# Turning the prompt attention's weights by DMA instead of TensorE and ScalarE

## The edit

The four transposes on TensorE, their PSUM bank and ScalarE's copy go. The sync engine issues one DMA transpose a pair, from `pbs` to one of two buffers `pts`, with two semaphores `a_dt`. VectorE's scaling of pair s waits for the transpose of pair s - 2, and the transpose of pair s for the products of pair s - 2. `output` is now done for each pair, in the odd slot two pairs behind the logits. The 64 transposes stand in the sync engine's program ahead of the stores of keys, values and cache windows.

```diff
--- before.py
+++ after.py
@@ -188,7 +188,8 @@
 
         attnT = qT
         sbs = [at(KB(137) + i * 2048, [512], F32) for i in range(3)]
-        pts = at(KB(143), [2, 2, 2 * 128], BF16).rearrange("p b u (k t) -> p b u k t", k=2)
+
+        pts = [at(KB(143) + i * 1024, [4, 128], BF16) for i in range(2)]
         pbs = [at(10304 + i * 1024, [2, 256], BF16) for i in range(2)]
         pq = [at(12352 + i * 256, [128], BF16) for i in range(2)]
         hm_b = at(12864, [128], BF16)
@@ -267,7 +268,9 @@
         p_cc, p_ch, a_cc, a_t1, v_hal, v_u, v_s1, v_s2, v_a, v_uo = (sem("cv_" + n) for n in ("cc", "ch", "ac", "t1", "hal", "u", "s1", "s2", "a", "uo"))
         v_cst = sem("v_cst")
         st_cst, st_kvo, st_win = sem("st_cst"), sem("st_kvo"), sem("st_win")
-        p_l, v_t, v_m, a_e, v_r, v_n, p_t, a_p, p_o, a_o = (sem("at_" + n) for n in ("l", "t", "m", "e", "r", "n", "pt", "p", "po", "o"))
+        p_l, v_t, v_m, a_e, v_r, v_n, p_o, a_o = (sem("at_" + n) for n in ("l", "t", "m", "e", "r", "n", "po", "o"))
+
+        a_dt = [sem(f"at_dt{i}") for i in range(2)]
         ld_k, ld_v = sem("ld_k"), [sem(f"ld_v{i}") for i in range(NVB)]
         sp_b, sv_k, sv_t, sv_m, sv_p, sv_o, sa_e, sv_r, sv_n = (sem("sm_" + n) for n in ("b", "k", "t", "m", "p", "o", "e", "r", "n"))
         a_mg, v_mg = sem("a_mg"), sem("v_mg")
@@ -400,6 +403,12 @@
 
             e.wait_ge(n_xb, 6)
             e.dma_start(out=sct[0:32], in_=sc).then_inc(c_sc, 16)
+
+            for p in range(NP):
+                e.wait_ge(v_n, 2 * p + 2)
+                if p >= 2:
+                    e.wait_ge(p_o, p - 1)
+                e.dma_start_transpose(out=pts[p % 2], in_=pbs[p % 2].rearrange("p u k -> p (u k)")).then_inc(a_dt[p % 2], 16)
             e.wait_ge(a_kvo, 1)
             e.dma_start(out=knp_out, in_=kvo[0][:, 0:256]).then_inc(st_kvo, 16)
             e.dma_start(out=vnp_out, in_=kvo[0][:, 256:512]).then_inc(st_kvo, 16)
@@ -719,29 +728,17 @@
                         ins = e.matmul(bk[:, u, 1:128], lhsT=ident_b, rhs=hm_b[:, 0:127], start=False, stop=(u == 1))
                 ins.then_inc(p_l, 1)
 
-            def turn(s):
-                e.wait_ge(v_n, 2 * s + 2)
-                if s >= 2 and s % 2 == 0:
-                    e.wait_ge(a_p, s // 2)
-                elif s == 0:
-                    e.wait_ge(a_kvo, 2)
+            def output(s):
+                m, blk, i = att_pair(s)
+                if s == 0:
                     e.wait_ge(v_v, 10)
-                for u in range(2):
-                    for kk in range(2):
-                        c0 = (s % 2) * 512 + (u * 2 + kk) * 128
-                        ins = e.transpose(out=bank16(5)[:, c0:c0 + 128], in_=pbs[s % 2][:, u, kk * 128:(kk + 1) * 128], identity=ident_b)
-                ins.then_inc(p_t, 1)
-
-            def output(q):
-                e.wait_ge(a_p, q + 1)
-                if q >= 2 and q % 2 == 0:
-                    e.wait_ge(a_o, q // 2)
-                for b2 in range(2):
-                    m, blk, i = att_pair(2 * q + b2)
-                    c0 = (q % 2) * 256 + b2 * 128
-                    for n, (u, kk) in enumerate(((0, 0), (0, 1), (1, 0), (1, 1))):
-                        ins = e.matmul(bank(6)[:, c0:c0 + 128], lhsT=vz[:, blk + kk, i, u, :], rhs=pts[:, b2, u, kk, :],
-                                       start=(n == 0), stop=(n == 3))
+                if s >= 4 and s % 4 == 0:
+                    e.wait_ge(a_o, s // 4)
+                e.wait_ge(a_dt[s % 2], 16 * (s // 2 + 1))
+                c0 = s % 4 * 128
+                for n, (u, kk) in enumerate(((0, 0), (0, 1), (1, 0), (1, 1))):
+                    ins = e.matmul(bank(6)[:, c0:c0 + 128], lhsT=vz[:, blk + kk, i, u, :], rhs=pts[s % 2][:, 2 * u + kk, :],
+                                   start=(n == 0), stop=(n == 3))
                 ins.then_inc(p_o, 1)
 
             def sample(v):
@@ -794,11 +791,9 @@
                 if t % 2 == 0:
                     if s < NP:
                         logits(s)
+                else:
                     if 0 <= s - 2 < NP:
-                        turn(s - 2)
-                else:
-                    if s % 2 == 1 and 0 <= (s - 3) // 2 < NP // 2:
-                        output((s - 3) // 2)
+                        output(s - 2)
                     if 0 <= s - S0 < NSEQ + 4:
                         sample(s - S0)
                 if t < NQS:
@@ -1024,14 +1019,8 @@
                     e.activation(out=sb, in_=sb, func=AF.Exp, bias=stat[:, st + u:st + u + 1],
                                  accum_out=stat[:, st + 2 + u:st + 3 + u]).then_inc(a_e, 1)
 
-            def turned(q):
-                e.wait_ge(p_t, 2 * q + 2)
-                if q >= 1:
-                    e.wait_ge(p_o, q)
-                e.activation(out=pts.rearrange("p b u k t -> p (b u k t)"), in_=bank16(5), func=AF.Identity).then_inc(a_p, 1)
-
             def output(r):
-                e.wait_ge(p_o, 2 * r + 2)
+                e.wait_ge(p_o, 4 * r + 4)
                 m, b0 = r // 2, r % 2 * 512
                 e.activation(out=attnT[:, m, b0:b0 + 512], in_=bank(6), func=AF.Identity).then_inc(a_o, 1)
 
@@ -1051,8 +1040,6 @@
                         queries(1 + t // 5, t % 5 // 2 - 1)
                     elif t % 5 == 0 and t >= 5:
                         queries(t // 5, 2)
-                if t % 2 == 0 and s % 2 == 1 and 0 <= (s - 3) // 2 < NP // 2:
-                    turned((s - 3) // 2)
                 if t >= NQS:
                     conv((t - NQS) // 13, (t - NQS) % 13)
                 if t % 2 == 0:
@@ -1333,7 +1320,7 @@
                 st = 32 + s % 3 * 4
                 e.wait_ge(v_r, s + 1)
                 if s >= 2:
-                    e.wait_ge(p_t, s - 1)
+                    e.wait_ge(a_dt[s % 2], 16 * (s // 2))
                 for u in range(2):
                     e.tensor_scalar(out=pbs[s % 2][:, u, 1:256], in0=sbs[s % 3][:, u * 256 + 1:(u + 1) * 256],
                                     scalar1=stat[:, st + 2 + u:st + 3 + u], scalar2=None, op0=ALU.mult).then_inc(v_n, 1)
@@ -1383,7 +1370,7 @@
                 if t >= NQS:
                     conv((t - NQS) // 13, (t - NQS) % 13)
 
-            e.wait_ge(p_o, NP // 2)
+            e.wait_ge(p_o, NP)
             for n in range(4):
                 rows, dst = (2, cst_p) if n < 2 else (32, cst_s)
                 e.wait_ge(p_st, 2 + n // 2)
```

## The program it belongs to

```python
def window_attend(q, k, v, dist, valid, rel_bias, sinks):
    s = jnp.einsum('...qhgd,...shd->...hgqs', q, k).astype(jnp.float32) * (HEAD_DIM ** -0.5)
    ...
    s = jnp.where(valid, s + bias, -jnp.inf)
    sink = sinks.astype(jnp.float32).reshape(N_KV_HEADS, GROUP, 1, 1)
    m = jnp.maximum(jnp.max(s, axis=-1, keepdims=True), sink)
    p = jnp.exp(s - m)
    p = p / (jnp.sum(p, axis=-1, keepdims=True) + jnp.exp(sink - m))
    return jnp.einsum('...hgqs,...shd->...qhgd', p.astype(v.dtype), v)

def decoder_layer(x, conv_prev, k_win, v_win, rel_bias, w_in, w_conv, w_conv_out, sinks,
                  w_attn_out, w_o, g_mix, g_ffn, w_gate, w_up, w_down):
    xn = rms_norm(x, g_mix)
    z = xn @ w_in
    # split into b_gate, c_gate, h_conv, q, k, v, gate_c, gate_a
    u = c_gate * h_conv
    conv_out, conv_state = short_conv(u, conv_prev, w_conv)
    y_conv = (b_gate * conv_out) @ w_conv_out
    ...
    y_attn = attn @ w_attn_out
    merged = jax.nn.sigmoid(gate_c) * y_conv + jax.nn.sigmoid(gate_a) * y_attn
    h = x + merged @ w_o
    hn = rms_norm(h, g_ffn)
    h = h + (jax.nn.silu(hn @ w_gate) * (hn @ w_up)) @ w_down
    return h, conv_state, k_state, v_state
```

## Where the time went without the edit

| | |
|---|---|
| time before, median of 3 runs | 1958.02 us (1957.59 to 1960.28) |
| profiled execution, its own time | 1957.14 us |
| its span (slowest core; all 1942.7 to 1955.6) | 1955.6 us |
| TensorE busy | 1923.4 us (98%) |
| VectorE, ScalarE, GpSimd busy | 734.6, 371.8, 175.5 us |
| granted TensorE clock, mean of each core | 0.995 to 0.999 |
| the chain that ended last | TensorE 94%, DMA 4% |
| DMA queue of GpSimd, of sync | 46.6%, 5.7% of 16 engines' span |

### Its profile

The page is one execution under the profiler, slowest core; times in us unless marked ns, Lnnn a source line. Parts: engine busy times, 40 slices in busy tenths (PEclk is TensorE's granted clock), DMA queues, the critical chain, the costliest instruction groups (busy, mean ns, idle before and its releaser), DMA issues.

```text
span 1955.6 us, 31273 instructions; the slowest of 8 cores (1942.7 to 1955.6 us)
## 1 busy us (share of the span) xinstructions
PE 1923.4 (98%) x12272; PEld 1001.7 (51%) x12272; DVE 734.6 (38%) x1416; ACT 371.8 (19%) x871; POOL 175.5 (9%) x201
## 2 busy tenths in 40 slices
PE   7999999999999999999999999999999999999998
PEld 6655565545555555345554545454545454544443
DVE  4446788622222222135115151515151424333236
ACT  3455555411111111123110000010000000000023
POOL 1221320100000010000010000000000000001000
PEclk9999999999999999999999999999999999999999
DMA  8993543635555574927084453535354553626324
GB/s 178 183 163 46 74 55 53 84 50 66 65 66 65 65 108 77 268 32 99 22 129 66 65 79 51 87 44 86 44 86 54 76 71 60 85 46 88 52 63 166
DMA packets 210169, 162.14 MB, mean 83 GB/s; under 512 B 15525, under 2 KB 194407, under 8 KB 206249
## 3 DMA queue, kind: packets, MB, share of 16 engines
q0 software_dynamic: 200448, 123.74, 46.6%
q1 hardware_dynamic: 9578, 36.39, 5.7%
HBM read 273.75 MB, written 14.03 MB: 147 GB/s over the span
## 4 chain that ended last, share of the span: by engine, by line
PE 94%; DMA 4%; ACT 1%; issue 1%; DVE 0%; DVEq 0%; SPq 0%; ACTq 0%; POOL 0%; POOLq 0%
PE psum L561 80%; PE psum L658 11%; DMA arena<-w_o 2%; DMA arena<-w_in 2%; DMA arena<-x_ext 1%; PE psum L743 1%; PE psum L715 1%; PE psum L732 1%; PE psum L870 0%; PE psum L631 0%; ACT arena L1031 0%; DVE arena L1500 0%; ACT arena L943 0%; PE psum L787 0%; PE psum L769 0%
## 5 line engine op out<-in xcount | busy, mean ns | idle before, releaser
L561 PE MATMUL psum<-arena 128*128 128x512 bf16 (+3 forms) x9488 | 1605.8, 332 | 11.4 <-ACT arena L949 6.7
L561 PEld LDWEIGHTS psum<-arena 128*128 128x128 bf16 x9488 | 816.6, 98 | 793.6 <-issue 15.7
L1465 DVE TENSOR_TENSOR arena<-arena,psum 128x512 bf16<-128x512 f32 (+1 forms) x132 | 73.2, 554 | 602.5 <-PE psum L561 602.5
L1475 DVE TENSOR_TENSOR arena<-arena,psum 128x512 f32<-128x512 f32 x360 | 246.3, 687 | 74.2 <-PE psum L561 73.6
L658 PE MATMUL psum<-arena 128*128 128x512 bf16 x1024 | 237.5, 378 | 0.0
L1108 ACT ACTIVATE arena<-psum 128x512 f32<-128x512 f32 (+1 forms) x132 | 64.7, 490 | 885.7 <-PE psum L561 885.7
L658 PEld LDWEIGHTS psum<-arena 128*128 128x128 bf16 x1024 | 95.0, 97 | 98.1
L1399 DVE TENSOR_TENSOR arena<-arena,psum 128x512 f32<-128x512 f32 (+1 forms) x48 | 26.6, 555 | 253.6 <-PE psum L561 253.6
L1076 ACT ACTIVATE arena<-psum 128x512 f32<-128x512 f32 (+1 forms) x96 | 47.1, 490 | 322.0 <-PE psum L561 322.0
L452 POOL DMA_DIRECT2D arena<-w_g x22 | 25.2, 1146 | 708.2 <-PE psum L561 708.2
L452 POOL DMA_DIRECT2D arena<-w_in x38 | 39.5, 1045 | 518.6 <-PE psum L561 333.6
(11 more groups left out here) (141 smaller groups left out, 718.8 us busy)
## 6 DMA issues: line engine op xcount, KB each, us to landing
arena<-w_in POOLq DMA_DIRECT2D x22, 1024.0 KB, 14.5
arena<-w_g POOLq DMA_DIRECT2D x22, 1024.0 KB, 9.3
arena<-w_u POOLq DMA_DIRECT2D x22, 1024.0 KB, 13.9
arena<-w_d POOLq DMA_DIRECT2D x22, 1024.0 KB, 8.1
arena<-x_ext SPq DMA_DIRECT2D x19, 1024.0 KB, 13.6
arena<-w_in POOLq DMA_DIRECT2D x16, 768.0 KB, 10.7
arena<-w_o POOLq DMA_DIRECT2D x8, 1024.0 KB, 32.6
y<-arena SPq DMA_DIRECT2D x8, 1024.0 KB, 3.9
```

What stands on the lines that cost most here:

```text
L561: ins = e.matmul(out, lhsT=l, rhs=r, start=(k == 0), stop=(k == last))
L1465: e.tensor_tensor(out=guT[j % 2][:, mi, r0:r0 + w], in0=sgl[it % NSG][:, 0:w], in1=bank((gate_bank[it] + 1) % 8)[:, 0:w], op=ALU.mult).the ...
L1475: e.tensor_tensor(out=hs, in0=hs, in1=bank(down_bank[g]), op=ALU.add).then_inc(v_dn, 1)
```

## Forecast, written ahead of the run

TensorE was taken as the bound in the attention stage: 20 to 24 us saved if transposes were in time (near 1936 us), against about 35 us lost over 64 pairs, less where sample slots are longer; forecast 1988 us, range 1934 to 2110.

## On the chip

New time over old: 1.0354, so slower.

The changed kernel takes 2025.0 to 2030.7 us against 1957.6 to 1960.3 us before: a ratio of 1.0354, 95% interval 1.034 to 1.0369. The medians are 2029.8 and 1958.6 us, 71 us apart.

What follows compares the result with a forecast made beforehand.

Steps and rivals of the forecast that it cites:

- Slower, by waits for the transpose: Attention stage: logits to scaling plus transpose exceed the pipeline, about 35 us lost over 64 pairs; chance of slower 0.57.
- One landing time of 4.5 to 5 us for every transpose: Attention stage: each 128 KB transpose taken to land in 4.5 to 5 us, weights loading beside it.
- a pipeline of one and a half pairs: Attention stage: logits to scaling, 2.5 us or more, plus the transpose must fit into one and a half pairs.
- 5.1 us a pair: Attention stage: (2.8 + 4.8) / 1.5 us for each pair of heads, against 4.5 us between logits before.
- the slack of 3 to 4 us: Attention stage: estimated time between scaled weights and their output products, without the turn and in slots without samples.
- 24.6 us for the turns: TensorE in the attention stage: all 256 transposes leave its stream, 96 ns each, 24.6 us together.
- 20 to 24: Whole kernel: the end comes 20 to 24 us earlier if the transposes are always in time.
- 1936: Whole kernel: time in us, approximate, if every transpose is in time and TensorE never waits.
- Turning by DMA can hardly be cheaper than a copy: DMA transposes in the attention stage: turning 2-byte elements costs at least a plain copy; 4.5 to 5 us taken.
- The strongest way to the other side: Attention stage: transpose takes 3 us or less even beside weight loads, TensorE never waits, about 1936 us; chance of faster 0.37.
- Nothing for the later stores: Stores of keys, values and windows come later, behind the last transpose; no time counted for them.

## Afterwards

### Why the prediction had the direction but not the size

The main cause: the DMA transposes share the DMA engines with the weight loads that run through the attention stage. 19 of the 64 land after 6.0 to 9.6 us, each beside a load, where an undisturbed one takes 2.4 us, and TensorE waits 57.8 us for 21 of the 64. With those loads cut to an eighth the changed kernel took 1955.6 us instead of 2029.8 us and TensorE's waits fell to 6.5 us, while the same cut left the kernel before where it was (ratio 1.0003).

The attention stage, in which nearly all of it happens, went on the slowest core from 299.2 to 367.7 us. The terms of these 68.5 us:

| term | us |
|---|---|
| the turns leave TensorE's stream, 64 x 0.22 | -14.1 |
| the waits for ScalarE's copies end | -2.1 |
| waits for the transposes | +57.8 |
| the rest, mostly groups that ran at the lower clock | +26.9 |

- **Slower, by waits for the transpose: right.** The forecast was 1988 us, in a range of 1934 to 2110; 2030 us lies in the range, but the loss is 71 us and not 30.
- **One landing time of 4.5 to 5 us for every transpose: wrong, and the step that failed first.** The time was put between a quiet store and a load at the start, and divided evenly over a pipeline of one and a half pairs, which gave 5.1 us a pair. There is no such typical transpose. Between loads most land in 2.4 us and almost nothing waits, as the slack of 3 to 4 us estimated in the prediction says; beside weight loads TensorE waits nine times for 4.5 to 6.0 us, which makes 44.9 of the 57.8 us. The median of 3.2 us lies within that slack, and still the waits are 57.8 us, because the tail makes them. The slack should have been set against the landing beside a load, counted for the loads of that stage.
- **The lower clock: left out of the sum.** After a wait of 4.95 us that ended at 150.7 us, TensorE's granted clock was 0.50 until 156.5 us, and eight matmuls took 3.62 us instead of 1.89. There are eleven such stretches in the stage, 57.9 us together, each beginning in a wait for a transpose or soon after one, and TensorE was busy for 47.9 us of them. If all work there took about twice as long, as those eight matmuls did, some 24 of the 26.9 us come from there, an estimate; about 3 us stay unexplained. Over the stage the clock is 0.92. The half groups, matmuls of 128 x 512 that make up most of the stage's work, took 252.9 us in it against 230.4 before. No run changed the clock alone; that it follows the waits is read from the fact that with the loads cut to an eighth, and 6.5 us of waits, it was 0.99 in the stage.
- **24.6 us for the turns: too large.** The figure was busy time, 96 ns each. A group's busy time includes a tail in which the next group already runs; from start to start four turns take 0.22 us, 14.1 us for all. With 62 of the 64 transposes left out and TensorE hardly waiting, the stage was 288.0 us, 282.7 without its remaining wait, which is 299.2 less 14.1 and 2.1 within 0.3 us, and about 281 without the work at the lower clock behind that wait too. So about 16 to 18 us was the most that the change could bring, not 20 to 24, and a kernel whose transposes were always in time would by this estimate have come out near 1941 or 1942 us, not 1936.
- **Turning by DMA can hardly be cheaper than a copy: right, and nearly as cheap.** Plain copies in the transposes' place landed in 2.0 us at the least and 2.2 at the median, the transposes in 2.4 at the least. Copies beside a load came late too and left the kernel at 2001.8 us. The Trainium skill, "Advanced Engine Details and Errata", section "X-Bar Transpose (TRN2)", says that transpose DMAs are as fast as regular ones; of a transfer that is alone, the trace nearly agrees (2.4 us against 2.0).
- **The strongest way to the other side**, a gain, was a transpose of 3 us or less even beside the loads. Quiet ones are that fast; those beside loads are not.
- **Nothing for the later stores: right, as far as seen.** The stores of keys, values and windows went out behind the last transpose, and the rest of the kernel after the stage grew no longer (2027.0 - 475.9, 1551.1 us after; 1955.6 - 401.4, 1554.2 before).

For the latest transpose the trace divides the delay. Its first packet moved 3.9 us after its issue instead of 1.2, and it landed 5.7 us after that instead of 1.2: of the 7.2 us more, 2.7 are the wait for the first packet and 4.5 the alternation with the load's packets. Two transposes that were issued within 0.1 us of a load moved their first packet on time and still landed after 6.9 and 6.0 us, so what comes after the first packet is enough by itself to be late. What stays open is how the delay of the others divides.

### What to carry to other kernels

A DMA put into a short dependency chain must be costed at its landing beside the largest load that runs in the same stage, not at the median: here one pair more of slack, with the same transposes, brought the kernel from 2029.8 to 1967.7 us. What an engine saves is read from start to start in the timeline, not from the busy time of short groups, which overlap. And an idle stretch of some microseconds on TensorE costs more than its length: here 57.8 us of waits came with work that took some 27 us longer, most of it at the lower clock.

### What was not expected of the hardware

A 128 KB DMA on the sync engine's queue, issued 3 to 5 us after loads on GpSimd's queue, moved no packet at all for its first 3 us, whether it was a transpose (791 packets of the load meanwhile) or a plain copy (951); undisturbed they start after 1.2 and 1.1 us. Only then did the queues take turns, for the transpose 277 packets to 283 in 1.5 us. A 128 x 512 transpose between SBUF buffers on quiet DMA engines landed in 2.4 us, only 0.4 us behind a plain copy of as many bytes. And seven transposes with hardly a packet of a load beside them took 3.4 to 3.9 us: beside each of them ran one packet of the queue that the profile calls instruction, and beside the one issued at 186.5 us nothing else. That this packet is the cause was not tested.
